# Sliding-window attention: two weight splits on GpSimd, another order of softmax and transposes, other PSUM banks

**Trace summary.** How to read it: one execution, slowest core, us unless ns; L and a number is a source line. 1 busy time by engine, 2 the same in 40 slices (tenths; PEclk the granted TensorE clock), 3 DMA queues, 4 the chain that set the end, 5 groups by cost and what they waited for, 6 DMA issues and landing times.

```text
span 1024.6 us, 15884 instructions
## 1 busy us (share of the span) xinstructions
PE 1016.0 (99%) x5922; PEld 886.7 (87%) x5922; DVE 780.9 (76%) x874; ACT 497.6 (49%) x536; POOL 98.4 (10%) x91
## 2 busy tenths in 40 slices
PE   8999999999999999999999999999999999999998
PEld 7888888888888888888888888888887898888888
DVE  6987866788788678787777787788668877887743
ACT  7455434544444354454444454464457854554432
POOL 0000013101100152000013100000330031000000
PEclk9999999999999999999999999999999999999999
DMA  9765356653553444655455645534663245544461
GB/s 324 260 211 198 131 176 209 262 205 102 202 190 123 165 164 169 212 194 180 152 170 203 238 169 199 192 138 144 201 232 119 84 170 201 195 174 166 149 195 65
DMA packets 32292, 185.27 MB, mean 181 GB/s; under 512 B 3840, under 2 KB 6400, under 8 KB 16128
## 3 DMA queue, kind: packets, MB, share of 16 engines
q1 hardware_dynamic: 32112, 184.77, 51.1%
q10 hardware_dynamic: 144, 0.03, 0.0%
HBM read 183.73 MB, written 1.05 MB: 180 GB/s over the span
## 4 chain that ended last, share of the span: by engine, by line
PE 95%; ACT 1%; DVE 1%; DMA 1%; SPq 1%; POOL 0%; issue 0%; POOLq 0%; DVEq 0%; ACTq 0%
PE ps L1142 94%; DMA stage<-w_in_dram 1%; DVE w_lo L641 1%; PE ps L1421 0%; ACT w_hi L330 0%; SPq L288 0%; ACT s_own L520 0%; SPq L286 0%; ACT x_sq L614 0%; POOL y_sq L1128 0%; PE ps L1388 0%; DVE x_sq L1060 0%; DVE s_own L994 0%; ACT q_t L510 0%; DVE sm L975 0%
## 5 line engine op out<-in xcount | busy, mean ns | idle before, releaser
L1142 PE MATMUL ps<-h,w_hi 128*128 128x512 f32 x1664 | 584.1, 396 | 2.1 <-DVE h L680 1.4
L1142 PE MATMUL ps<-h,w_lo 128*128 128x256 f32 x1664 | 464.2, 279 | 0.0
L641 DVE TENSOR_TENSOR w_lo<-stage,w_hi 128x2048 fp32r<-128x2048 f32 (+1 forms) x190 | 396.9, 2098 | 29.6 <-ACT w_hi L330 29.3
L1142 PEld LDWEIGHTS ps<-h,w_hi 128*128 128x128 f32 x1664 | 312.1, 188 | 75.6 <-DVE w_lo L1076 1.0
L330 ACT ACTIVATE w_hi<-stage 128x2048 fp32r<-128x2048 f32 (+1 forms) x190 | 326.7, 1727 | 9.7 <-PE ps L1142 8.9
L1142 PEld LDWEIGHTS ps<-h,w_lo 128*128 128x128 f32 x1664 | 313.6, 188 | 0.3
L1142 PE MATMUL ps<-act_t,w_hi 128*128 128x512 f32 (+1 forms) x726 | 245.7, 387 | 0.0
L1142 PE MATMUL ps<-act_t,w_lo 128*128 128x256 f32 x704 | 196.3, 279 | 0.0
L1142 PEld LDWEIGHTS ps<-act_t,w_hi 128*128 128x128 f32 x726 | 134.7, 188 | 29.8
L362 ACT ACTIVATE tmp<-ps 128x1024 f32<-128x1024 f32 x44 | 45.2, 1026 | 192.8 <-PE ps L1142 192.8
L1142 PEld LDWEIGHTS ps<-act_t,w_lo 128*128 128x128 f32 x704 | 132.7, 188 | 0.0
(11 more groups left out here) (158 smaller groups left out, 739.1 us busy)
## 6 DMA issues: line engine op xcount, KB each, us to landing
stage<-w_in_dram SPq DMA_DIRECT2D x85, 1024.0 KB, 4.8
stage<-w_out_dram SPq DMA_DIRECT2D x64, 704.0 KB, 4.0
stage<-w_ret_dram SPq DMA_DIRECT2D x24, 1024.0 KB, 4.9
stage<-w_ret_out_dram SPq DMA_DIRECT2D x8, 1024.0 KB, 4.8
stage<-w_q_dram SPq DMA_DIRECT2D x4, 1024.0 KB, 4.9
stage<-w_o_dram SPq DMA_DIRECT2D x4, 1024.0 KB, 6.0
stage<-w_in_dram SPq DMA_DIRECT2D x8, 256.0 KB, 5.5
x<-x_t_dram SPq DMA_DIRECT2D x8, 128.0 KB, 5.9
```

The costliest lines, as they stand in the source:

```text
L641: nc.vector.tensor_tensor(w_lo[:, s, 0:n], stage[:, s, 0:n], w_hi[:, s, 0:n].bitcast(F32), ALU.subtract).then_inc(lo_ready, 1)
L1142: return nc.tensor.matmul(out_, w, x_, start=start, stop=stop)
```

**Starting point.**

| what | value |
|---|---|
| time, median of 3 | 1026.74 us (1025.99 to 1026.99) |
| profiled execution: time, span | 1026.68 us, 1024.6 us |
| PE busy | 1016.0 us (99%) |
| PEld (weight loads) busy | 886.7 us (87%) |
| DVE (VectorE) busy | 780.9 us (76%) |
| ACT (ScalarE) busy | 497.6 us (49%) |
| POOL (GpSimd) busy | 98.4 us (10%) |
| granted TensorE clock | 1.00 of full speed |

**Reference program.**

```python
def window_attention(h, k, v, w_q, q_norm, sinks, w_o):      # 16 heads of 64, 2 key/value heads
    q = rope_half(rms_norm((h @ w_q).reshape(b, s, ATT_QH, ATT_HD), q_norm))
    # blocks of 128 queries against their own and the previous block of 128 keys
    ...
        sc = jnp.einsum('bqkgd,bjkd->bkgqj', qx, kx) * scale
        sc = jnp.where(valid, sc, NEG_INF)
        p = jax.nn.softmax(jnp.concatenate([sc, sink_logits], axis=-1), axis=-1)[..., :-1]
        return jnp.einsum('bkgqj,bjkd->bqkgd', p, vx)
    ...
    return o @ w_o
```

**Patch.** GpSimd subtracts for the low parts of the units u - 1 and u, in place of VectorE. VectorE normalises OWN_0 ahead of the rotation of the last block of queries, and waits for GpSimd's two splits (`lo_ready`) before its next one. The scores of TWO_1B move from banks 1 and 2 to 6 and 7 and so come behind the exponentials of TWO_1A, after the first `wo` unit; transposed probabilities, values and the output projection get other banks, the lists of TensorE and ScalarE are reordered to match, and the next feed-forward's first group waits for four finished output tiles.

```diff
--- before.py
+++ after.py
@@ -52,10 +52,10 @@
 
 K_BANK = 6
 Q_T_BANKS = ((1, 3), (2, 3))
-SCORE_BANKS = ((4, 5), (6, 7), (4, 5), (4, 5), (6, 7), (1, 2))
-P_T_BANKS = ((0, 1), (6, 7), (0, 1), (7, 0), (2, 1), (1, 2))
-VALUE_BANKS = (0, 0, 7, 0)
-WO_BANKS = (3, 4, 5, 6)
+SCORE_BANKS = ((4, 5), (6, 7), (4, 5), (4, 5), (6, 7), (6, 7))
+P_T_BANKS = ((0, 1), (6, 7), (0, 1), (1, 0), (1, 0), (1, 0))
+VALUE_BANKS = (0, 0, 6, 7)
+WO_BANKS = (3, 2, 4, 5)
 
 WARM_UP = 9
 SLOTS = 4
@@ -568,27 +568,27 @@
                 squares(1, 0)
                 rows_of_p(TWO_0A, 0)
                 rows_of_p(TWO_0A, 1)
+                rows_of_p(TWO_0B, 0)
+                squares(1, 1)
                 heads_to_rows(1, 0)
-                rows_of_p(TWO_0B, 0)
                 rows_of_p(TWO_0B, 1)
-                squares(1, 1)
                 rows_of_p(OWN_0, 0)
+                rows_of_p(OWN_0, 1)
                 heads_to_rows(1, 1)
-                rows_of_p(OWN_0, 1)
-                split(u + 1)
                 output_hi(0)
                 exps(OWN_1)
+                split(u + 1)
+                output_hi(1)
                 exps(TWO_1A)
-                output_hi(1)
                 split(u + 2)
+                rows_of_p(OWN_1, 0)
+                rows_of_p(OWN_1, 1)
                 exps(TWO_1B)
-                split(u + 3)
-                rows_of_p(OWN_1, 0)
                 rows_of_p(TWO_1A, 0)
                 rows_of_p(TWO_1A, 1)
-                rows_of_p(OWN_1, 1)
+                split(u + 3)
+                output_hi(2)
                 split(v)
-                output_hi(2)
                 rows_of_p(TWO_1B, 0)
                 rows_of_p(TWO_1B, 1)
                 split(v + 1)
@@ -1019,25 +1019,25 @@
                 nc.vector.tensor_scalar(neg_sinks[:], sinks[:], -1.0, None, ALU.mult)
                 softmax_front(TWO_0A)
                 softmax_front(TWO_0B)
-                split(u - 1)
                 q_rope(0, 0)
                 softmax_sums(TWO_0A).then_inc(sums_ready, 1)
                 softmax_sums(TWO_0B).then_inc(sums_ready, 1)
                 q_scale(0, 0, 1)
                 softmax_front(OWN_0)
                 q_rope(1, 0)
-                split(u)
+                softmax_back(OWN_0)
                 q_rope(1, 1)
-                softmax_back(OWN_0)
                 q_scale(1, 0, 2)
                 softmax_front(OWN_1)
                 out_lo(0)
                 softmax_front(TWO_1A)
                 softmax_back(OWN_1)
+
+                dve.wait_ge(lo_ready, u + 1)
+                split(u + 1)
+                out_lo(1)
+                softmax_back(TWO_1A)
                 softmax_front(TWO_1B)
-                out_lo(1)
-                split(u + 1)
-                softmax_back(TWO_1A)
                 split(u + 2)
                 softmax_back(TWO_1B)
                 split(u + 3)
@@ -1133,6 +1133,12 @@
             square_sum(2)
             square_sum(3)
             square_sum(ATT)
+            for u in (FIRST["wo", 0] - 1, FIRST["wo", 0]):
+
+                pool.wait_ge(lo_ready, u)
+                pool.wait_ge(hi_ready, u + 1)
+                nc.gpsimd.tensor_tensor(w_lo[:, u % SLOTS, :], stage[:, u % SLOTS, :],
+                                        w_hi[:, u % SLOTS, :].bitcast(F32), ALU.subtract).then_inc(lo_ready, 1)
             square_sum(5)
 
 
@@ -1178,7 +1184,7 @@
                 m, u = FFN_NORM[f], FIRST["in", f] + 2 * g
 
                 pe.wait_ge(in_free, GROUPS * f + g + 1 + 2 * i)
-                if g == 0 and m - 1 == RET:
+                if g == 0 and m - 1 in (RET, ATT):
 
                     pe.wait_ge(x_done, CREDIT + DT * (m - 1) + 4)
                 if g == (2 if m in LATE_NORMS else 1):
@@ -1490,51 +1496,51 @@
                 transposed_p(TWO_0A, 1)
                 transposed_p(TWO_0B, 0)
                 transposed_p(TWO_0B, 1)
+                pe.wait_ge(q_squared[1][0], 1)
+                q_transposes(1, 0)
                 pe.wait_ge(exp_done, OWN_0 + 1)
                 masks(OWN_1)
-                pe.wait_ge(q_squared[1][0], 1)
-                q_transposes(1, 0)
-                head_scores(OWN_1)
-                pe.wait_ge(pt_ready[TWO_0B][0], 1)
-                pe.wait_ge(pt_ready[TWO_0B][1], 1)
-                masks(TWO_1A)
-                pe.wait_ge(q_squared[1][1], 1)
-                q_transposes(1, 1)
                 pe.wait_ge(pt_ready[TWO_0A][0], 1)
                 transposed_p(OWN_0, 0)
                 pe.wait_ge(pt_ready[TWO_0A][1], 1)
                 transposed_p(OWN_0, 1)
-                head_scores(TWO_1A)
+                head_scores(OWN_1)
+                pe.wait_ge(q_squared[1][1], 1)
+                q_transposes(1, 1)
+                pe.wait_ge(pt_ready[TWO_0B][0], 1)
+                pe.wait_ge(pt_ready[TWO_0B][1], 1)
+                masks(TWO_1A)
 
                 pe.wait_ge(pt_ready[OWN_0][0], 1)
                 values(TWO_0A, 0)
                 values(OWN_0, 0)
-
-                pe.wait_ge(pt_ready[OWN_0][1], 1)
-                masks(TWO_1B)
-                head_scores(TWO_1B)
-
-                pe.wait_ge(pt_ready[OWN_0][1], 1)
+                head_scores(TWO_1A)
+
                 wo_tiles(0, range(2))
                 values(TWO_0B, 1)
                 values(OWN_0, 1)
+                wo_tiles(0, range(2, 4))
                 pe.wait_ge(exp_done, OWN_1 + 1)
-                wo_tiles(0, range(2, 6))
+                wo_tiles(0, range(4, DT))
                 pe.wait_ge(exp_done, TWO_1A + 1)
-                wo_tiles(0, range(6, DT))
+                masks(TWO_1B)
+                head_scores(TWO_1B)
                 transposed_p(OWN_1, 0)
                 pe.wait_ge(o_lo[1], 1)
                 transposed_p(OWN_1, 1)
                 wo_tiles(1, range(3))
-                pe.wait_ge(exp_done, TWO_1B + 1)
+                pe.wait_ge(pt_ready[OWN_1][0], 1)
                 transposed_p(TWO_1A, 0)
+                pe.wait_ge(pt_ready[OWN_1][1], 1)
                 transposed_p(TWO_1A, 1)
                 wo_tiles(1, range(3, 6))
+                pe.wait_ge(exp_done, TWO_1B + 1)
                 values(OWN_1, 2)
                 values(TWO_1A, 2)
                 wo_tiles(1, range(6, DT))
+                pe.wait_ge(pt_ready[TWO_1A][0], 1)
+                transposed_p(TWO_1B, 0)
                 pe.wait_ge(pt_ready[TWO_1A][1], 1)
-                transposed_p(TWO_1B, 0)
                 transposed_p(TWO_1B, 1)
                 wo_tiles(2, range(4))
                 values(OWN_1, 3)
```

**Effect.** Slower: a run takes 0.76% more time than it did.

The changed kernel took 1033.78 us (median of 6, 1031.70 to 1035.63), the kernel before, run beside it, 1026.37 us: a ratio of 1.0076 (95% interval 1.0063 to 1.0089), about 7.8 us slower by that ratio (the two medians differ by 7.4 us). The profiled execution took 1034.54 us with a span of 1032.6 us.

A forecast was written before the change was run, and what follows sets the result against it. TensorE was taken to bound the attention stage. Losses of 2.6 and 2.0 us from the two GpSimd splits, less 0.8 us of removed waits, gave 3.8 us more: 1030.5 us, range 1025.3 to 1034.5.

The forecast's parts named there:

- That a GpSimd split takes 4.6 us and starts when the VectorE split before it ends: Attention stage, first split: 2048 columns take about 4.6 us, estimated by size, from 771.68 to about 776.3.
- That the sum ending VectorE's first rotation of query heads would be held until the split ends, and TensorE's transposes with it, 2.6 us lost: First rotation: sum due at 773.09 is 3.2 us late; transposes wait from 774.40 to about 777.0, losing 2.6 us.
- that sum of 3.8 us: Attention stage: 2.6 us first split plus 2.0 us second split minus 0.8 us of removed waits.
- That the second split would hold the head norm ahead of the own-block exponentials, 2 us: After ScalarE's half at 785.73: second split lies across the head norms' short two-operand steps, adding 2 us.
- That the removed waits would give back 0.8 us: TensorE in the attention stage: new order, earlier normalisation and other banks remove waits worth 0.8 us, at most about 1.8.
- That VectorE would win time by losing two splits of 2.29 us: VectorE in the attention stage: freed of two 2.29 us instructions; it gets 2.29 us back after the first hold.
- The strongest way to the other side: Attention stage: GpSimd's reads interleave with VectorE's, nothing is delayed, three waits go: 1025.0 us; no separate chance given.

**Why the prediction was right, and which of its terms were off.**

The main cause of the loss is that the two weight splits on GpSimd kept VectorE's instructions waiting, on the way to TensorE's next work. With both splits given back to VectorE and the new order and banks kept, the kernel was 1.5 us slower than before (ratio 1.0015); with both on GpSimd it is 7.8 us slower (1.0076). The prediction said slower by 3.8 us by this mechanism; the direction and the cause held, and the size was about twice that. The waits that it forecast were there and no longer than it said; a cost that it left out and a gain that did not come made up the difference. That the measured 1033.78 us still lay below the upper bound of 1034.5 us was the width of the range and not the sum.

- **That a GpSimd split takes 4.6 us and starts when the VectorE split before it ends.** It took 4.56 us and started 0.1 us behind that end.
- **That the sum ending VectorE's first rotation of query heads would be held until the split ends, and TensorE's transposes with it, 2.6 us lost.** The sum took 3.77 us in place of 0.69, and TensorE waited 2.35 us for it. That it was GpSimd's access and not a late result is shown by a GpSimd subtraction which nothing uses, put at the same place in the kernel before: it stretched the same sum to 2.82 us and made that kernel 2.5 us slower (1.0024).
- **What that step left out: TensorE's clock.** Behind the 2.35 us wait the granted clock stood at 0.50 until 780.4 us, and the same work took 1.62 us more than before. A second such stretch, behind the later waits, cost 1.60 us. These 3.2 us were in no term of the sum, and are the larger part of the 4.9 us by which the attention stage, 8.7 us longer than before, exceeded that sum of 3.8 us.
- **That the second split would hold the head norm ahead of the own-block exponentials, 2 us.** Right in place; as a total it was too small, because of the clock: with this split alone on GpSimd the attention stage was 2.95 us longer than with none, of which 1.34 us are waits and about 1.5 us half clock. The step held was one with a single tensor and a per-partition scalar, 3.54 us in place of 0.23. The exponentials, and the squares queued behind them on ScalarE, came that much later, and TensorE waited for the squares.
- **That the removed waits would give back 0.8 us.** This step failed in sign. With the splits back on VectorE the order and banks alone lengthened the stage by 0.90 us. The waits moved: two waits for ScalarE's copies of the rotated heads (0.69 and 0.74 us) became one of 1.67 us, because ScalarE's copy now stands behind the squares of the last rotation, and VectorE makes that rotation only after the own-block normalisation. And the last scores, which had filled TensorE's time between the first values and the output projection, were moved away, so 0.94 us for the low part of the first output showed there.
- **That VectorE would win time by losing two splits of 2.29 us.** It lost the work, but TensorE did not gain: VectorE's steps were stretched by 6.4 us in all (3.77 - 0.69 and 3.54 - 0.23), longer than the 4.6 us that both splits had taken it, and at worse points, ahead of results that TensorE was about to need.

The strongest way to the other side, that the two engines interleave and the kernel takes 1025.0 us, is refuted: the held steps ended right behind the split (the sum 0.54 us, the norm step 0.02 us), and behind a GpSimd subtraction of 3.60 us in place of 4.56 the same sum ended 0.55 us behind that one; and even without any hold the new order did not shorten the waits: 2.61 us with both splits back on VectorE, 1.79 us before.

**What to carry to other kernels.**

Before giving work to an idle GpSimd, look at which VectorE instructions on SBUF operands fall due while it runs: here a 4.61 us instruction on GpSimd stretched a 0.23 us step by 3.3 us, and what it cost was set by TensorE's next work waiting behind that step. Price a new wait of TensorE with the half-clock stretch behind it, when the trace has one: here 3.2 us on top of 5.1 us of waits. A reordering that removes a wait must be followed to the next item of every in-order list, since here the waits only moved.

**What the runs showed of the hardware.**

- A VectorE step with a single tensor operand in SBUF and a per-partition scalar, 128x8, was held by a GpSimd subtraction (3.54 us in place of 0.23) as a sum of two tensors in SBUF was (3.77 us in place of 0.69), while a reduction over SBUF (0.69 us) and two steps with one operand in PSUM (0.74 us) ran beside such a subtraction at their usual time.
- A GpSimd subtraction of 2048 columns took 4.56 us with two different tensors and 3.60 us with the same tensor as both operands. The two also differ in the type written (fp32r and f32), and no run separates these.
- After single waits of 2.35 us and of 2.11 us TensorE ran some 3 us at half clock; after waits of 1.40 us and of 1.67 us in other runs the clock stayed at full speed, and of two waits of 1.95 us in one stage the first was followed by full and the second by half clock.
